# Moving eight of layer 1's modulation chunks from the input projection into the attention of a two-layer hybrid step

## What was changed

In layer 1 four modulation chunks instead of twelve stand between the chunks of the input projection, four in the retention stage as before, and the eight of unit 5 stand in the attention, where layer 0 has those of unit 3. With them, unit 4's row is made in the retention stage instead of late in the projection, and unit 5's row behind the attention's last division instead of in the retention stage. The read of the second sub-layer's scale and shift (`load_sb(3)`), which takes its scale from unit 5, stands behind the store of that row. Layer 0 and the number of chunks stay as they are.

```diff
-        ada_extra = [0] + [1] * (NC - 2) + [0]
-        ADA_RET = 2 * DK - sum(ada_extra)
-        assert ADA_RET == NT + 1
+        ada_extra = [[0] + [1] * (NC - 2) + [0], [0, 1, 0, 0, 1, 0, 0, 1, 0, 0, 1, 0, 0, 0]]
+        ADA_RET = NT + 1
...
-                for _ in range(ada_extra[c_]):
+                for _ in range(ada_extra[l][c_]):
                     add_ada(l, 1 + a // DK, a % DK)
                     a += 1
             UKV[l] = add("split", w_ukv[l].rearrange("(k p) n -> p k n", p=P), SLOT, 1024, (ukv_psum, 8 * (l + 1)))
             for k in range(DK - ADA_RET, DK):
-                add_ada(l, 2, k)
-            if l == 0:
-                for k in range(DK):
-                    add_ada(1, 0, k)
+                add_ada(l, 2 - l, k)
+            for k in range(DK):
+                add_ada(1, 2 * l, k)
...
-                    store_mod(ADA_UNITS * l + 1)
+                    if l == 0:
+                        store_mod(1)
...
-                    load_gate(l, 0)
-                    store_mod(ADA_UNITS * l + 2)
+                    if l == 0:
+                        load_gate(0, 0)
+                    store_mod(ADA_UNITS * l + 2 - l)
+                    if l:
+                        load_gate(1, 0)
...
                     pool.wait_ge(s_psum, 24 * (l + 1))
-                    load_sb(2 * l + 1)
                     if l == 0:
+                        load_sb(1)
                         store_mod(ADA_UNITS)
+                    else:
+                        store_mod(2 * ADA_UNITS - 1)
+                        load_sb(3)
...
-                            make_modrow(ADA_UNITS * l + 1)
+                            if l == 0:
+                                make_modrow(1)
...
-                    make_modrow(ADA_UNITS * l + 2)
+                    make_modrow(ADA_UNITS * l + 2 - l)
...
                     divide(NT - 1)
-                    if l == 0:
-                        make_modrow(ADA_UNITS)
+                    make_modrow(ADA_UNITS + 2 * l)
                     split_to(OUT[l, 0]["m"] + 1)
...
-                        for _ in range(ada_extra[c_]):
+                        for _ in range(ada_extra[l][c_]):
                             ada_chunk()
...
-                    pe.wait_ge(modrow_made, ADA_UNITS * (l + 1))
+                    pe.wait_ge(modrow_made, (ADA_UNITS, 2 * ADA_UNITS - 1)[l])
...
-                        if l == 0 and u in ADA_AT:
+                        if u in ADA_AT:
                             ada_chunk()
```

More of the change, by code:

```diff
@@ L124, in hybrid_step @@
         gate_done, up_done, down_done = sem("gate_done"), sem("up_done"), sem("down_done")
-        ada_extra = [0] + [1] * (NC - 2) + [0]
-        ADA_RET = 2 * DK - sum(ada_extra)
-        assert ADA_RET == NT + 1
+        ada_extra = [[0] + [1] * (NC - 2) + [0], [0, 1, 0, 0, 1, 0, 0, 1, 0, 0, 1, 0, 0, 0]]
+        ADA_RET = NT + 1
+        assert [sum(q) for q in ada_extra] == [2 * DK - ADA_RET, DK - ADA_RET]
         IN, UKV, OUT = {}, {}, {}
```

## The program it belongs to

```python
def adaln(cvec, w_ada, b_ada):
    mod = jax.nn.silu(cvec) @ w_ada + b_ada              # w_ada[l]: 1024 x 6144 float32
    return [m[:, None, :] for m in jnp.split(mod, 6, axis=-1)]

for l in range(DEPTH):                                   # DEPTH = 2
    sh1, sc1, g1, sh2, sc2, g2 = adaln(c, w_ada[l], b_ada[l])     # c_ctx for context tokens
    h = modulate(rmsnorm(ys, attn_norm[l]), sh1, sc1)    # xn * (1 + scale) + shift
    out = mix_latent(h, ...)                             # h @ w_in, retention, attention, @ w_out
    ys = ys + g1 * out
    h = modulate(rmsnorm(ys, ffn_norm[l]), sh2, sc2)
    ys = ys + g2 * channel_mixer(h, l, ...)              # dense in layer 0, 8 experts in layer 1
```

## The kernel as it stood

| | |
|---|---|
| time, median of 3 (lowest to highest) | 1385.85 us (1384.45 to 1390.74) |
| profiled execution: time, span | 1389.81 us, 1388.2 us |
| TensorE busy, share of the span | 1266.3 us, 91% |
| VectorE, ScalarE, GpSimd busy | 61%, 47%, 15% |
| chain that ended last: TensorE, VectorE, DMA | 78%, 11%, 4% |
| a 512-column product in the chain of layer 1 at full granted clock | 0.23 us |
| mean of a low half (`wlo`, L1368) | 2.13 us |
| layer 1: projection, attention, output projection begin at | 610.3, 779.6, 818.6 us |
| layer 1: end of VectorE's last division of the attention | 816.4 us |

### Profiler output for the unedited kernel

How to read it: one execution, slowest core, us unless ns; L and a number is a source line. 1 busy time by engine, 2 the same in 40 slices (tenths; PEclk the granted TensorE clock), 3 DMA queues, 4 the chain that set the end, 5 groups by cost and what they waited for, 6 DMA issues and landing times.

```text
span 1388.2 us, 17898 instructions
## 1 busy us (share of the span) xinstructions
PE 1266.3 (91%) x6450; PEld 1042.9 (75%) x6451; DVE 844.8 (61%) x934; ACT 649.5 (47%) x818; POOL 210.6 (15%) x288
## 2 busy tenths in 40 slices
PE   4899988988999999979998997799999999999994
PEld 0676665768999999967776775588888888888872
DVE  0533465673343333463356676588888888987988
ACT  1342334432232322324233543377877877776771
POOL 1211932121000000021093212000000000000044
PEclk9899999988999999989999998799999999999998
DMA  9665654659444253236565033489889989889991
GB/s 339 201 235 199 239 195 171 208 167 364 170 138 134 91 172 100 99 116 245 182 233 205 25 112 109 188 288 370 328 330 366 333 329 372 326 333 348 333 376 46
DMA packets 99945, 316.41 MB, mean 228 GB/s; under 512 B 7552, under 2 KB 36448, under 8 KB 93744
## 3 DMA queue, kind: packets, MB, share of 16 engines
q1 hardware_dynamic: 89808, 280.73, 55.5%
q0 software_dynamic: 10080, 34.92, 7.8%
HBM read 298.28 MB, written 17.34 MB: 227 GB/s over the span
## 4 chain that ended last, share of the span: by engine, by line
PE 78%; DVE 11%; DMA 4%; issue 3%; ACT 3%; POOL 0%; SPq 0%; ACTq 0%; DVEq 0%
PE bank L1702 16%; PE bank L1704 15%; PE bank L1703 15%; PE bank L698 6%; PE bank L681 4%; PE bank L683 4%; PE bank L682 4%; PE bank L1715 3%; DMA raw<-in_w_in 3%; PE bank L750 2%; DVE wlo L1368 2%; PE bank L1867 2%; DMA raw<-in_w_ada 2%; PE bank L1878 1%; DVE wlo L402 1%
## 5 line engine op out<-in xcount | busy, mean ns | idle before, releaser
L402 DVE TENSOR_TENSOR wlo<-raw,whi 128x1408 fp32r<-128x1408 f32 (+1 forms) x126 | 176.9, 1431 | 43.2 <-ACT whi L397 42.9
L402 DVE TENSOR_TENSOR wlo<-rawx,whi 128x1408 fp32r<-128x1408 f32 (+2 forms) x126 | 181.7, 1481 | 19.6 <-ACT whi L397 19.4
L397 ACT ACTIVATE whi<-raw 128x1408 fp32r<-128x1408 f32 (+1 forms) x126 | 150.7, 1215 | 70.2 <-PE bank L1704 69.9
L1368 DVE TENSOR_TENSOR wlo<-raw,whi 128x2048 fp32r<-128x2048 f32 (+3 forms) x42 | 89.1, 2126 | 144.5 <-ACT whi L1148 144.4
L1702 PE MATMUL bank<-whi,xeh 128*128 128x512 f32 (+1 forms) x432 | 164.1, 380 | 2.9 <-DVE xel L560 1.5
L397 ACT ACTIVATE whi<-rawx 128x1408 fp32r<-128x1408 f32 (+2 forms) x126 | 150.8, 1214 | 31.4 <-PE bank L1704 30.7
L1704 PE MATMUL bank<-whi,xel 128*128 128x512 f32 (+1 forms) x432 | 162.7, 377 | 0.0
L1703 PE MATMUL bank<-wlo,xeh 128*128 128x512 f32 (+1 forms) x432 | 161.1, 373 | 0.0
L1148 ACT ACTIVATE whi<-raw 128x2048 fp32r<-128x2048 f32 (+3 forms) x42 | 72.3, 1722 | 175.8 <-DMA raw<-in_w_in 138.8
L1702 PE MATMUL bank<-whi,hTh 128*128 128x512 f32 (+2 forms) x336 | 127.4, 379 | 11.5 <-DVE wlo L1368 9.0
L1703 PE MATMUL bank<-wlo,hTh 128*128 128x512 f32 (+2 forms) x336 | 124.2, 370 | 0.0
(11 more groups left out here) (314 smaller groups left out, 2394.2 us busy)
## 6 DMA issues: line engine op xcount, KB each, us to landing
raw<-in_w_ada SPq DMA_DIRECT2D x48, 1024.0 KB, 6.6
raw<-in_w_exp_gate SPq DMA_DIRECT2D x36, 704.0 KB, 6.1
raw<-in_w_exp_up SPq DMA_DIRECT2D x36, 704.0 KB, 6.2
rawx<-in_w_exp_gate SPq DMA_DIRECT2D x36, 704.0 KB, 6.7
rawx<-in_w_exp_up SPq DMA_DIRECT2D x36, 704.0 KB, 7.0
raw<-in_w_exp_down SPq DMA_DIRECT2D x45, 512.0 KB, 5.6
rawx<-in_w_exp_down SPq DMA_DIRECT2D x45, 512.0 KB, 5.7
raw<-in_w_in SPq DMA_DIRECT2D x16, 1024.0 KB, 5.1
```

The costliest lines, as they stand in the source:

```text
L397: s.activation(expert_split(wflat[0], n), expert_raw(n), ACT.Copy).then_inc(unit_hi, 1)
L402: v.tensor_tensor(expert_split(wflat[1], n), expert_raw(n), expert_split(wflat[0], n).bitcast(f32), ALU.subtract).then_inc(unit_lo, 1)
L1368: v.tensor_tensor(wlo[:, q["m"] % RING, 0:z], raw[:, q["n"] % RING, 0:z], whi[:, q["m"] % RING, 0:z].bitcast(f32), ALU.subtract).then_inc( ...
```

## Expected

TensorE was taken to bound layer 1's projection and attention; -14 + 7 + 6 gave about -1 us, and 1384 us was predicted, 8 in 10 between 1376 and 1391, within 0.5% at 0.66.

## On the chip

New time over old: 0.9972, so close to no change.

The median is 1384.61 us (20 runs, 1380.9 to 1387.14) against 1388.31 us for the kernel before, also of 20 runs: ratio 0.9972, 95% interval 0.9959 to 0.9986, so about 4 us or 0.3% faster. The profiled execution's span is 1380.8 us, with 7.4 us less than that of before; 4.1 us of this difference lie ahead of layer 1, where the kernels do the same work.

The account below looks back on a forecast made before the run.

Parts of the forecast that it names:

- -14 in the projection: Layer 1's projection: loses eight modulation chunks, most of TensorE's waits and some half-speed products, put at 14 us.
- +7 in the attention: Layer 1's attention: gains eight chunks; layer 0's with eight takes 33.70 us against 26.90, so 6.8 us more, perhaps 8.
- +6 in a wait behind it: Behind layer 1's attention: TensorE waits for the third output chunk, delayed by the second sub-layer's scale, 2 to 10 us, likeliest 6.
- the retention: Layer 1's retention stage: the prediction's sum has no term for it.
- Eight chunks at 1.00 us: Layer 1's projection: eight modulation chunks at 1.00 us each leave it, 8 us.
- 4.45 us of waits: Layer 1's projection: most of TensorE's 4.45 us of waiting goes, since weights arrive further ahead in the ring.
- 1.5 us of half-clock products: Layer 1's projection: some 1.5 us of half-speed products behind TensorE's waits go.
- The store: Behind layer 1's attention: GpSimd takes 6.4 us to see a stored row, made at about 817 and stored by 824.
- The reads: Behind layer 1's attention: the scale's read, 17 us before the change, ends between 833 and 841 after the store by 824.
- The other side: Whole kernel: full 17 us read and attention chunks at half clock, 2 us each, 12 us slower, 1398 us; over 0.5% slower 0.14.
- a quick read: Behind layer 1's attention: if the scale's read is quick, the kernel gains about 6 us, 1380 us.

## Review

### Why the prediction was right in its outcome and off in its terms

The kernel got about 4 us faster, 1384.6 us, and the forecast was 1384 us, with most weight on a change of under 0.5%, from a sum of -14 in the projection, +7 in the attention and +6 in a wait behind it. A modulation chunk is 1 MB of weights that TensorE multiplies straight from the ring of three slots through which the weights of the projection pass too. The main cause of the small outcome is as forecast: taking eight of these chunks out of the projection gives 16.0 us back, and the same eight cost 9.4 us in the attention and 4.7 us behind it. The terms missed as follows: the projection by 2.0 us, the retention by 1.2 us and the wait with what goes with it by 1.3 us to the better, the attention by 2.4 us to the worse, so that the misses partly cancel. That the absolute time agrees to a microsecond is partly luck: the median of the kernel before was 1385.85 us in the three runs known then, and 1388.31 us in twenty.

**The projection, forecast -14 us, measured -16.0.** Eight chunks at 1.00 us, 4.45 us of waits and 1.5 us of half-clock products were the right terms. The chunk was mis-sized: the chain books 1.00 us, but the products on either side show that one takes 1.20 us off TensorE's stream, since the product behind it starts late too. 8 x 1.20 + 4.4 + 1.8 (nine products of 0.43 us where 0.23 is usual, behind the longest wait) is 15.8. That the waits hang on the ring's slots is shown by the chain of the kernel before: the next weight chunk is loaded only when the modulation chunk has been multiplied, and the longest wait ends behind that load and the two halves made of it.

```profile
641.71 1.04 PE bank L1715 x8
642.77 6.05 DMA raw<-in_w_in
648.84 1.92 ACT whi L1148
650.86 2.30 DVE wlo L1368
653.20 0.61 PE bank L1702
```

The queue that issues these loads (SyncE) waited 119.8 us, in twelve waits, for TensorE to use modulation chunks in that stage, and 72.3 us, in four, after the change. The kernel before with seven of these chunks cut to a sixteenth of their columns, but still loaded in their places, agrees: a cut chunk still took 0.4 to 0.5 us of its 1.20, 5.3 us of the 16.0 came, and TensorE's waits for low halves grew from 4.4 to 6.1 us; with the loads moved away these waits are gone. ScalarE's own wait for weights in the projection tells the same. In the waits of the weight tile after, cut to that stage:

```profile
  ACT whi L1154: 34.3, 6
```

It waited 70.3 us, eleven times, before.

**The retention, forecast unchanged, measured -1.2 us.** This step was missing. GpSimd used to issue two reads of the gate and then a store, waited 6.43 us for it, and made the keys' factors 1.2 us too late for TensorE, which stood idle for 0.95 us, up to 770.19. The change puts the store first. The kernel before with this alone waits 2.36 us, and its retention is 46.10 us instead of 47.27, the same as with the whole change.

**The attention, forecast +7 us, up to 8, measured +9.4.** The forecast took the difference between layer 0's attention, which has eight chunks, and layer 1's, which had none: 33.70 against 26.90 us. That was the right model for the work, but it set a clock of 1.00 against one of 0.87 and allowed too little for it. Layer 1's attention begins with a half-clock stretch before the change and after it (6.4 us at 0.51, 6.9 us at 0.52), and layer 0's has none. At full clock, as it ran in the kernel before with the store moved, layer 1's attention takes 28.24 us instead of 30.89; these 2.65 us and the pair's 6.8 us make up the measured 9.4. The work itself is TensorE time, one for one. In the chain after, chunks start 4.39 us apart where two of the attention's head units and one chunk alternate, and in TensorE's timeline a head unit without a chunk takes 1.60 us:

```profile
783.34 1.00 PE bank L1721 x8
...
787.73 1.00 PE bank L1721 x8
```

```profile
794.17 0.50 PE L1894 MATMUL bank<-const,proj 128*128 128x128 f32 x3
...
795.77 0.50 PE L1894 MATMUL bank<-const,proj 128*128 128x128 f32 x3
...
797.37 0.50 PE L1894 MATMUL bank<-const,proj 128*128 128x128 f32 x3
```

So a chunk costs 4.39 - 2 x 1.60 = 1.19 us here, as much as in the projection. Multiplying seven of the chunks a second time, by zeros, adds 0.88 us each at full clock.

**Behind the attention, forecast a wait of 2 to 10 us, likeliest 6; measured 2.9 us, and 1.4 us ahead of it.** The mechanism is the one named: the last unit's row can only be read back once it is stored, VectorE stands in make_scale, which makes the second sub-layer's scale, until the reads land, and the low half of the third output chunk stands behind it. The store was mis-sized: it was seen 2.7 us after its issue, and the forecast took 6.4 us, GpSimd's wait for a store behind two gate reads; with the store ahead of them in the kernel before, that wait was 2.36 us. The reads took 14.3 us, within the 9 to 17 assumed. The last of them to land, at 823.35, is the norm's weights, which don't depend on the row and were issued behind its reads; the row's own four landed 5.6 to 10.5 us after their issues, the last of which was at 811.2, so by 821.7 at the latest. No run issued the weights' read earlier. With the low half moved ahead of make_scale the wait is gone and the stretch is back at 37.67 us (37.66 before). The Trainium skill (DMA: Bandwidth & Descriptors, "Two DMAs through the same engine are not ordered") says that an engine has to wait for the first transfer's semaphore before it issues one that depends on it. The kernel does so, and the trace shows what it costs, 2.05 us of GpSimd's waiting between store and read; no run left this wait out. The 1.4 us ahead of the wait are TensorE at a granted clock of 0.82 while it turns the last attention rows, against 1.00 before. This was not foreseen, and why the half-clock stretch comes there was not settled.

**The other side.** The forecast named, as the strongest way to a slower kernel, half clock for all the attention's chunks and a slow read, 12 us more. The granted clock was half for the first chunk only (0.52 up to 765.2 us) and 1.00 behind it. For a quick read the forecast gave 6 us faster; with the shortest wait that it named, 2 us, its terms add up to 5.

### What to carry to other kernels

Work that is moved from one TensorE-bound stage to another costs there nearly what it gave (9.4 us for 9.6 us here), so the gain is in what hung on its old place: here ring slots that held the next weights back, with 4.4 us of waits and 1.8 us of half-clock products behind them. What the move makes later, here 4.7 us behind the attention, can eat that gain. Price an inserted instruction by the distance between its neighbours, not by its own row. When a result is made later, look for the in-order engine that waits for it and put the work that others need ahead of that wait: two lines moved on VectorE took away all of the new wait, and that kernel took 0.9912 of the time of the kernel before against 0.9972 for the change.

### What the runs showed that was not expected

TensorE's half-clock stretches (1.2 of 2.4 GHz) move under small changes by more than some of the terms of the sum. Two executions of the change have one at the same place (6.9 us at the start of layer 1's attention, 40.32 us both times), and a kernel that differs only behind the attention has 41.96 us at 0.88. The kernel before has one at the same place (30.89 us at 0.89); with only the store moved, and its retention 1.2 us shorter, it has none there (28.24 us at 1.00) and half clock at the attention's end (0.79 over its last 8.2 us). The kernel before with seven of the projection's chunks cut has the same 28.24 us at 1.00 with its retention as long as before (47.21 us), so the length of the retention alone doesn't fix it. The Trainium skill (TensorE: Matmul & The Clock Gate, "What's actually happening") gives TensorE two clock levels, 1.2 and 2.4 GHz; this trace agrees, with 0.52 and 1.00 in the two parts of the attention. So two stages are compared at equal clock, or by what they would take at full clock.

An equal granted clock is not quite enough either. At 1.00, 512-column products start 0.232 us apart in the projection and 0.229 us in the expert layer of the change, but 0.227 us and 0.232 us in the kernel with seven of the chunks multiplied twice. Over the expert layer, where TensorE is busy for 485 us, that is an estimated 6 us, more than the whole change is worth, and its cause stays open.
